# Foreground prep and pooling tiles: which engine copies them out of PSUM

### What does this kernel compute?

```python
u = h @ w_in                                  # combined input projection
cq, ckv_raw, kr, g_mla, px, g_pool, cb, cc, ch, g_conv = jnp.split(u, offs, axis=-1)
q = (rmsnorm(cq, g_q) @ w_uq).reshape(B, L, MLA_HEADS, QK_DIM)
q_nope, q_rope = q[..., :NOPE_DIM], q[..., NOPE_DIM:]      # q_rope, kr: apply_rope
ckv = rmsnorm(ckv_raw, g_kv)
kv = (ckv_all @ w_ukv).reshape(B, -1, MLA_HEADS, NOPE_DIM + V_DIM)
attn = mla_attention(q_nope, q_rope, kv[..., :NOPE_DIM], kr_all, kv[..., NOPE_DIM:])
pool = pool_mix(px, pool_w, pool_s)           # centred means over 2, 4, 8, 16 positions
conv = cb * short_conv(cc * ch, conv_w)
y = x + gate * (concat(silu(g_mla) * attn, silu(g_pool) * pool, silu(g_conv) * conv) @ w_out)

def apply_rope(x, cos, sin):
    x1, x2 = x[..., :AXIS_DIM], x[..., AXIS_DIM:]
    return concat([x1 * cos - x2 * sin, x2 * cos + x1 * sin])
```

### What was edited?

Three kinds of evacuation change engine. The copy of every pooled tile goes from VectorE to ScalarE. The copies of head 0's qn and kn tiles go to ScalarE too (`fg=True`); those of heads 1 to 3 stay on VectorE. The rope, wherever it is used, first copies its 64 rows from PSUM to the SBUF tile ropeA, on ScalarE for head 0 and on VectorE elsewhere, and all that follows reads SBUF: the two 32-row copies, and both multiplications. The cosine product, which read PSUM, is now made in place in ropeA.

```diff
-        def rope(ps_ap, ps_key, half, out_ap, out_key):
-            S.add("dve", lambda e: e.tensor_tensor(out=ropeA[:, :], in0=ps_ap[0:64, :], in1=cs[:, 0, hsl(half)],
-                                                   op=ALU.mult),
-                  reads=[ps_key, "c_cs"], writes=["ropeA"])
-            S.add("dve", lambda e: e.tensor_copy(out=ropeS[0:32, :], in_=ps_ap[32:64, :]),
-                  reads=[ps_key], writes=["ropeS"])
-            S.add("dve", lambda e: e.tensor_copy(out=ropeS[32:64, :], in_=ps_ap[0:32, :]),
-                  reads=[ps_key], writes=["ropeS"])
+        def rope(ps_ap, ps_key, half, out_ap, out_key, copy_eng="dve"):
+            if copy_eng == "dve":
+                S.add("dve", lambda e: e.tensor_copy(out=ropeA[:, :], in_=ps_ap[0:64, :]),
+                      reads=[ps_key], writes=["ropeA"])
+            else:
+                S.add("act", lambda e: e.activation(out=ropeA[:, :], in_=ps_ap[0:64, :], func=AF.Copy),
+                      reads=[ps_key], writes=["ropeA"])
+            S.add("dve", lambda e: e.tensor_copy(out=ropeS[0:32, :], in_=ropeA[32:64, :]),
+                  reads=["ropeA"], writes=["ropeS"])
+            S.add("dve", lambda e: e.tensor_copy(out=ropeS[32:64, :], in_=ropeA[0:32, :]),
+                  reads=["ropeA"], writes=["ropeS"])
             S.add("dve", lambda e: e.tensor_tensor(out=ropeS[:, :], in0=ropeS[:, :], in1=cs[:, 1, hsl(half)],
                                                    op=ALU.mult),
                   reads=["ropeS", "c_cs"], writes=["ropeS"])
+            S.add("dve", lambda e: e.tensor_tensor(out=ropeA[:, :], in0=ropeA[:, :], in1=cs[:, 0, hsl(half)],
+                                                   op=ALU.mult),
+                  reads=["ropeA", "c_cs"], writes=["ropeA"])
...
-                    S.add("dve", lambda e: e.tensor_copy(out=pooledT[:, g, :], in_=psG[a][0:64, :]),
+                    S.add("act", lambda e: e.activation(out=pooledT[:, g, :], in_=psG[a][0:64, :], func=AF.Copy),
                           reads=[pk], writes=["pooled%d" % g])
...
-                        S.add("dve", lambda e: e.tensor_copy(out=qnT[hh][:, hsl(half)], in_=psG[a][:, :]),
-                              reads=[pk], writes=["qnT%d_%d" % (hh, half)])
+                        if fg:
+                            S.add("act", lambda e: e.activation(out=qnT[hh][:, hsl(half)], in_=psG[a][:, :],
+                                                                func=AF.Copy),
+                                  reads=[pk], writes=["qnT%d_%d" % (hh, half)])
+                        else:
+                            S.add("dve", lambda e: e.tensor_copy(out=qnT[hh][:, hsl(half)], in_=psG[a][:, :]),
+                                  reads=[pk], writes=["qnT%d_%d" % (hh, half)])
...
-                        rope(psG[a], pk, half, qrT[hh][0:64, hsl(half)], "qrT%d_%d" % (hh, half))
+                        rope(psG[a], pk, half, qrT[hh][0:64, hsl(half)], "qrT%d_%d" % (hh, half),
+                             "act" if fg else "dve")
...
-            p0 = prep_tiles(0)
+            p0 = prep_tiles(0, fg=True)
```

More of the change, by code:

```diff
@@ L633, in pooly_tile, with prep_tiles @@
                 return f
-            def prep_tiles(h):
+            def prep_tiles(h, fg=False):
                 hh = h % 2
@@ L672, in f @@
                                 reads=[keykv, "ckvall_ctx" if kb == 0 else "ckvall_cur%d" % k], writes=[pk])
-                        S.add("dve", lambda e: e.tensor_copy(out=knT[hh][:, kb * 512:(kb + 1) * 512], in_=psG[a][:, :]),
-                              reads=[pk], writes=["knT%d_%d" % (hh, kb)])
+                        if fg:
+                            S.add("act", lambda e: e.activation(out=knT[hh][:, kb * 512:(kb + 1) * 512],
+                                                                in_=psG[a][:, :], func=AF.Copy),
+                                  reads=[pk], writes=["knT%d_%d" % (hh, kb)])
+                        else:
+                            S.add("dve", lambda e: e.tensor_copy(out=knT[hh][:, kb * 512:(kb + 1) * 512],
+                                                                 in_=psG[a][:, :]),
+                                  reads=[pk], writes=["knT%d_%d" % (hh, kb)])
                     return f
```

### Where does the old version spend its time?

One profiled execution on the slowest core, in us unless ns is written; L12 is line 12 of the kernel. 1 busy time (PEld: TensorE's weight loads), 2 busy tenths in 40 slices (PEclk: granted clock), 3 DMA queues, 4 the chain that ended last, 5 costly groups with the idle time before them and its releaser, 6 DMA issues.

```text
span 604.4 us, 7684 instructions; the slowest of 8 cores (594.1 to 604.4 us)
## 1 busy us (share of the span) xinstructions
PE 479.7 (79%) x2488; PEld 210.1 (35%) x2532; DVE 280.0 (46%) x413; ACT 232.0 (38%) x311; POOL 160.6 (27%) x157
## 2 busy tenths in 40 slices
PE   0241999995888889886598599999688899998992
PEld 0020446442333333333243144644332333333430
DVE  1036361178944444441243635128892564640437
ACT  1253231242144545454023923143114546565213
POOL 1016001001025556475201000002003555576000
PEclk9985899999989999899798589999897999999996
DMA  7999975348003546559638105634100000035008
GB/s 149 252 151 141 161 110 70 36 126 104 2 1 58 71 64 90 69 65 167 89 52 106 26 1 77 88 50 110 13 1 0 2 0 1 0 49 92 1 2 278
DMA packets 41398, 44.18 MB, mean 73 GB/s; under 512 B 7360, under 2 KB 37440, under 8 KB 41168
## 3 DMA queue, kind: packets, MB, share of 16 engines
q0 software_dynamic: 35792, 32.09, 38.9%
q1 hardware_dynamic: 5568, 11.59, 6.0%
HBM read 68.95 MB, written 6.82 MB: 125 GB/s over the span
## 4 chain that ended last, share of the span: by engine, by line
PE 55%; DVE 13%; DMA 10%; ACT 9%; issue 7%; POOL 2%; SPq 1%; DVEq 0%; POOLq 0%; ACTq 0%
PE psS L515 17%; PE psS L832 7%; DMA ring<-w_mod 7%; ACT hT L724 4%; PE psS L712 4%; PE psB L515 4%; PE psS L716 4%; PE psO L732 4%; DMA xT_s<-xT 4%; PE psS L326 3%; PE psD L745 2%; PE psB L832 2%; PE psS L503 2%; DVE ropeS L340 2%; DVE ropeS L342 2%
## 5 line engine op out<-in xcount | busy, mean ns | idle before, releaser
L739 POOL TENSOR_TENSOR ps<-hT 128x512 bf16<-128x512 bf16 x96 | 117.0, 1227 | 129.1 <-ACT hT L724 121.6
L724 ACT ACTIVATE hT<-psS 128x1024 bf16<-128x1024 f32 x96 | 96.3, 1019 | 94.5 <-PE psS L716 43.3
L515 PE MATMUL psS<-hT,ring 128*128 128x512 bf16 (+1 forms) x498 | 120.0, 394 | 12.2 <-ACT hT L420 6.6
L712 PE MATMUL psS<-qnT,knT 128*128 128x512 bf16 x184 | 71.9, 391 | 12.9 <-ACT hT L724 12.0
L515 PEld LDWEIGHTS psS<-hT,ring 128*128 128x128 bf16 (+1 forms) x512 | 51.3, 101 | 77.3 <-issue 22.8
L716 PE MATMUL psS<-qrT,krall 68*128 68x512 bf16 x192 | 74.8, 389 | 0.4
L732 PE MATMUL psO<-hT 128*128 128x512 bf16 x182 | 57.0, 390 | 2.7 <-ACT hT L724 2.0
L286 POOL DMA_DIRECT2D ring<-w_in x12 | 10.7, 894 | 146.5 <-PE psS L515 83.4
L832 PE MATMUL psS<-mixT,ring 128*128 128x512 bf16 x203 | 46.6, 384 | 0.2
L758 DVE TENSOR_TENSOR R<-psO,R 128x512 f32<-128x512 f32 x16 | 11.1, 692 | 66.6 <-ACT R L756 36.6
L326 PE MATMUL psS<-mixT,ones 128*128 128x512 bf16 x40 | 16.5, 495 | 31.3 <-ACT mixT L403 31.2
(11 more groups left out here) (129 smaller groups left out, 585.5 us busy)
## 6 DMA issues: line engine op xcount, KB each, us to landing
ring<-w_mod POOLq DMA_DIRECT2D x12, 1024.0 KB, 11.5
ring<-w_in POOLq DMA_DIRECT2D x8, 1024.0 KB, 11.0
xT_s<-xT SPq DMA_DIRECT2D x8, 512.0 KB, 15.5
ring<-w_out POOLq DMA_DIRECT2D x4, 1024.0 KB, 15.5
yT<-xT_s SPq DMA_DIRECT2D x16, 256.0 KB, 2.7
ckvT_out<-ckvT SPq DMA_DIRECT2D x4, 512.0 KB, 2.7
ring<-w_in POOLq DMA_DIRECT2D x2, 896.0 KB, 15.7
ring<-w_uq POOLq DMA_DIRECT2D x2, 576.0 KB, 6.1
```

Of the source, the lines that this page charges most:

```text
L515: S.add("pe", lambda e, a=a, k=k, s=s, off=off, w=w, cw=cw, half=half: e.matmul(psG[a][0:cw, :], ring[s][:, k * w + off:k * w + off + cw], ...
L712: S.add("pe", lambda e, kt=kt, a=a: e.matmul(psG[a][:, :], knT[hh][:, kt * 128:(kt + 1) * 128], qnT[hh][:, hsl(qh)], start=True, stop=Fals ...
L724: S.add("act", lambda e: e.activation(out=pT[:, p * 1024:(p + 1) * 1024], in_=psS[p][:, :], func=AF.Exp, scale=ATTN_SCALE), reads=["psG%d" ...
L739: S.add("pool", lambda e: e.tensor_tensor(out=ps2[:, jp % 3, :], in0=pT[:, s0 * 512:(s0 + 1) * 512], in1=pT[:, (s0 + 1) * 512:(s0 + 2) * 5 ...
```

### How fast was the old version?

| | before |
|---|---|
| time, median of two runs | 603.12 us (601.6 to 604.65) |
| profiled execution: time, span of the slowest core | 606.08 us, 604.4 us |
| spans of the eight cores | 594.1 to 604.4 us |
| busy: PE, DVE, ACT, POOL | 479.7, 280.0, 232.0, 160.6 us |
| chain that ended last: PE, DVE, DMA, ACT | 55%, 13%, 10%, 9% |

### Did it help?

The edit saved 0.86% of the run time.

The kernel after takes 597.82 us (median of 11 runs) and the kernel before, run beside it, 602.85 us (10 runs). The ratio is 0.9914 with a 95% interval of 0.9899 to 0.9930, about 5.2 us less. One run of each kernel, in which one die was slowed down, is left out of the ratio.

The account below looks back on a forecast made before the run. The prediction took VectorE to bound the foreground stage before the change and TensorE after it. From 603.1 us it took 9.4 us for the two stages and 3 us for the background rope, giving about 590.5 us, range 584 to 598.

Parts of the forecast that it names:

- both savings in the sum: Foreground stages of both layers: 9.4 us from moves to ScalarE; background tiles: about 3 us from the rope's earlier bank release.
- VectorE limits the foreground stage, and relieving it makes TensorE the limit: Foreground stage, both layers: VectorE falls from about 21 to about 11 us, ScalarE rises to about 13, TensorE becomes the limit.
- TensorE has 14.5 us of work left in the stage, so 4.7 us a layer are saved: Foreground stage after TensorE's restart at 150.03 us: scores could start 5.8 us earlier, of which 4.7 us a layer is taken.
- The ScalarE moves end with the stage: Moves to ScalarE act in the foreground stage of both layers: 4.7 us per layer, 9.4 us in all.
- The rope gives its bank back after one operation, so the 5.3 us of waits of the kn tiles (k without rope) go, and 3 us are saved: Background tiles: PSUM bank released after one VectorE operation, not three; of 5.3 us in six kn waits, about 3 stay saved.
- The rope needs about 1 us less of VectorE where it reads SBUF: Foreground rope: its two 32-row copies read SBUF at half the price per column, some 1 us less of VectorE.
- The prediction's own way to the other side: ScalarE's queue delays score and pooled tiles, attention units wait for weight loads, longer rope chain costs a little: 604 us.
- The strongest rival: Layer 0's attention: modulation weights' loads pace it, so reordering leaves it within 1.5 us of 125, time 596 to 598.

### Why was the prediction half right, and its size wrong?

The forecast was 590.5 us, 12.6 us less than before, with a range of 584 to 598 us; measured was a ratio of 0.9914, about 5.2 us less. That the measured 597.8 us lies just inside the range is luck: both savings in the sum were too large, and a gain that was not foreseen made up for part of it. The main cause of the gain is that VectorE, the limit of the foreground stage, was relieved. The main cause of the miss is the new rope in the background tiles, those of heads 1 to 3 that run inside the attention units, all in one PSUM bank. It was credited with 3 us, and by itself it made the kernel 0.27% slower (605.5 us against 604.1, ratio 1.0027, interval 1.0009 to 1.0044). The moves to ScalarE without it, credited with 9.4 us, gave more than the whole change: 596.4 us, ratio 0.9883, about 7.1 us. Of these only about 4.3 us are in the two stages where all 9.4 were expected.

- *VectorE limits the foreground stage, and relieving it makes TensorE the limit.* Right. VectorE's busy time in the stage fell from 21 to 11 us, ScalarE had about 12 us with its four copies ahead of the restart, and TensorE, once it had restarted, waited for others only about 0.6 us of its 17.8, where it was 2.6 us before.
- *TensorE has 14.5 us of work left in the stage, so 4.7 us a layer are saved.* The size was wrong: from restart to scores it takes 17.7 us (mean of eight cores, layer 0), 2.5 us less than before, and the whole stage, from its first tile, is 1.9 and 2.2 us shorter. Two terms of TensorE's work were too small. A value tile takes 0.53 us from start to start and not 0.45. And about 4 us of the stage run at half clock, which costs half of that, 2 us; TensorE has stood still for 5.2 us before it, until VectorE is out of the convolution, and the sum had priced all tiles at full clock.
- *The ScalarE moves end with the stage.* Missed. With them alone the attention units, whose instructions they don't touch, fell by 1.8 us in layer 0 and 2.2 us in layer 1, and their time at half clock fell from 13.3 to 7.3 and from 4.7 to 0.5 us, with no less waiting of TensorE in them. In layer 1 the stretch at half clock that began 3.7 to 5.4 us behind the first score matmul in all eight cores is left in one. TensorE's waits in the stage ahead of it had fallen from 2.8 to 0.9 us. In layer 0 why the clock stayed up is open. All are means over the cores of one execution each.
- *The rope gives its bank back after one operation, so the 5.3 us of waits of the kn tiles (k without rope) go, and 3 us are saved.* The first half was right: those waits were gone in every core. The step that failed is what follows. The prediction looked at the release of the bank and not at VectorE's own queue behind it. The kn tile's copy still stands behind the whole rope, and the modulation step (32 one-column matmuls) that comes next in the same bank waits for this copy. In layer 0 three waits of 0.9 us for the bank and three of 0.9 us for the copy became three of 2.5 us for the copy, and the attention took 125.1 us instead of 123.5, with 17.2 us at half clock instead of 13.3. In layer 1, which has no modulation step, the attention fell from 103.5 to 98.7 us. Against the kernel with the moves alone (121.7 and 101.2 us) the rope cost 3.4 us in layer 0 and gave 2.5 in layer 1. TensorE's waits in layer 0's attention come to 22.9 us a core in one and 23.0 in the other, so the 3.4 us are not more waiting. They go with the clock: 9.9 us more at half clock (17.2 against 7.3) cost up to half of that, 5 us.
- *The rope needs about 1 us less of VectorE where it reads SBUF.* True in the foreground, where its two 32-row copies take 0.42 us each and took 0.68. In the background the prediction left out that the copy from PSUM is one VectorE operation more, of 0.68 us, and the first of the two 32-row copies takes 0.88 us there. So the chain from the rope to the end of the kn copy grew from 4.42 to 4.97 us. The prediction's own way to the other side had said that a longer rope chain costs a little.

What shows that the wait behind the rope is the cause: with the background tiles of the kernel after put in another order, the second kn ahead of the first qr (the q tile that takes the rope), the modulation step's three waits fell from 2.5 to 0.2 us, layer 0's attention from 125.1 to 114.9 us, and the time to 590.0 us (ratio to before 0.9767, interval 0.9735 to 0.9800). All waits of TensorE in that stage fell by 5.6 us a core, and the time at half clock from 17.2 to 6.3 us. The two overlap, as TensorE also waits while the clock is low, so the 10.2 us can't be split into them. The same order with the old rope left layer 0 at 123.7 us, since the step then waited 1.8 us for the rope's third operation. The strongest rival, that the modulation weights' loads pace these units, does not fit: TensorE waited 6.4 us a core for them before this edit of the order and 6.5 after it.

Not settled is how much of each difference belongs to the clock's own timing: between the cores of one execution the half-clock time in layer 0's attention of the old kernel lay between 9 and 18 us with nearly the same waits.

### What carries over to other kernels?

An early release of a buffer moves the wait to whatever is behind it: follow the bank's next two users, and ask for each in whose in-order queue its own evacuation stands, before the saved wait is booked as time. Price the work that becomes the limit by start-to-start times in the stage itself, and at the clock that it will have there after the wait ahead of it. Compare where TensorE's waits lie and not only their sum: here six waits of 0.9 us joined into three of 2.5 us cost 3.4 us in a stage whose waits added up to the same. A change made of two parts is worth running in its parts: here one gave 7.1 us and the other took 1.6.

### What did the runs show of the hardware?

The tile view of the kernel after, duration in ns (min/median/max) of the rope's two 32-row copies within SBUF:

```profile
L343 DVE COPY ropeS<-ropeA x20: 414/876/880, 81.1 to 523.3; 32x512 f32<-32x512 f32 x20
L345 DVE COPY ropeS<-ropeA x20: 415/417/418, 81.6 to 524.3; 32x512 f32<-32x512 f32 x20
```

In each of the eight cores the first copy took 0.88 us in the 12 cases in which GpSimd was adding at the same time, and 0.41 to 0.42 us in the 8 in which it was not; the second never met GpSimd and took 0.42 us. From PSUM the same copy took 0.68 us whatever GpSimd did. The Trainium skill, in "SBUF — State Buffer", section "SBUF: two separate sides", says that VectorE's two-port operations and GpSimd share a pair of ports under an exclusive lock, which the one that comes second waits for; the traces agree in kind, with 0.88 against 0.42 us; the copy became longer by 0.46 us, where the addition had 0.60 us still to run. The Trainium skill, in "VectorE: DVE Perf Modes", section "Why PSUM operands drop a tier", says that an fp32 operand in PSUM keeps VectorE from the faster mode; the traces agree, with 0.68 against 0.42 us.

The granted clock went with the length of the wait ahead of a modulation step. In layer 0 three such steps of each core stand right behind a unit's fourth background tile, 24 in the eight cores, and wait for VectorE. The table has in how many cases a stretch at half clock (1.2 and not 2.4 GHz) began during the wait, the step or the 3 us behind it:

| wait of the step | kernel | followed by half clock |
|---|---|---|
| 2.5 us | after | 24 of 24 |
| 2.5 us | before, with the new rope alone | 22 of 24 |
| 1.8 us | before, other order | 19 of 24 |
| 0.9 us | before | 9 of 24 |
| 0.9 us | after, with the old rope where VectorE copies | 1 of 24 |
| 0.2 us | after, other order | 0 of 24 |

That the two kernels with 0.9 us differ, 9 against 1, shows that the wait alone does not decide it; what else does was not found.
